# Sixteen raw weight buffers in place of nine, and every low half formed on VectorE, in an eight-core decoder layer

### What is the reference?

```
h  = RMSNorm(x)
z  = h @ W_in                      # 1024 x 2560: attention q, k, v and the RWKV-7 inputs
A  = causal sliding-window attention (window 128, ALiBi, sinks)
R  = RWKV-7 time mixing (token shift, decay, delta-rule state over all tokens before)
x  = x + concat([A, R]) @ W_out    # 1024 x 1024
x  = x + relu(RMSNorm(x) @ W_up)^2 @ W_down   # 1024 x 4096, 4096 x 1024
out = RMSNorm(x)
```

### What was edited?

Three things. The ring of raw pieces gets 16 buffers: the 7 new ones lie where nothing is live when they are filled, and `SLOTS` gives the order in which the pieces go round. To make room, the tiles of the MLP move to other addresses. All low halves of the 72 pieces are formed on DVE; `on_pool` is gone, so POOL has nothing to do after rstd but two small roots (`ss`). And chains of semaphores for the norms are merged into one each with counted steps (`rs_norm`, `x2_norm`, `fin_norm`, `vr`, `den`), which waits for the same events. The diff, cut to its core:

```diff
 RAW = 9
+EXTRA = 7
...
+SLOTS = [2, 3, 4, 5, 6, 7, 8, 9, 10, 11, 0, 1, 12, 13, 14, 15]
+def slot_of(q):
+    return q % RAW if q < N_IN else SLOTS[(q - N_IN) % len(SLOTS)]
+def loads_before(q):
+    s = slot_of(q)
+    units = sum(u % RAW == s for u in range(min(q, N_IN)))
+    return (1 <= s <= TILES) + units + max(q - N_IN, 0) // len(SLOTS)
...
-def on_pool(m):
-    return m % 3 == 2
...
+        w_raw += [at_byte(f"w_raw{RAW + i}", LATE_AT + 4 * KB4 + KB4 * i) for i in range(2)]
+        w_raw.append(at_byte(f"w_raw{RAW + 2}", LATE_AT + 13 * KB4))
+        w_raw.append(at_byte(f"w_raw{RAW + 3}", LATE_AT + 17 * KB4))
+        w_raw.append(at_byte(f"w_raw{RAW + 4}", LATE_AT + 19 * KB4))
+        w_raw += [at_byte(f"w_raw{RAW + 5 + i}", STAGE_2_END + KB4 * i) for i in range(2)]
...
         def wait_low(eng, q):
-            m = q - N_IN
-            if m < 0 or on_pool(m):
-                eng.wait_ge(low_pool, min(q + 1, N_IN) + sum(on_pool(j) for j in range(m + 1)))
-                if N_ALL <= q < N_IN:
+            if q < N_IN:
+                eng.wait_ge(low_pool, q + 1)
+                if q >= N_ALL:
                     eng.wait_ge(low_half_v, q - N_ALL + 1)
             else:
-                eng.wait_ge(low_v, sum(not on_pool(j) for j in range(m + 1)))
+                eng.wait_ge(low_v, q - N_IN + 1)
...
             def load_w(q):
-                if q >= RAW:
+                s = slot_of(q)
+                if q >= N_IN + len(SLOTS):
+                    wait_low(sp, q - len(SLOTS))
+                elif s >= RAW:
+                    sp.wait_ge(proj_full, units_done(N_ALL if s < RAW + 3 else N_IN, 2))
+                elif q >= N_IN:
+                    wait_low(sp, s + RAW * ((N_IN - 1 - s) // RAW))
+                elif q >= RAW:
                     wait_low(sp, q - RAW)
...
-            for q in range(1, N_IN + RAW):
+            for q in range(1, N_IN + len(SLOTS)):
                 load_w(q)
...
-            def split_piece(m):          # POOL
-                if on_pool(m):
-                    pool.wait_ge(w_hi_ok, m + 1)
-                    TT_(w_lo[m % RING][:], w_raw[(N_IN + m) % RAW][:], w_hi[m % RING][:].bitcast(F32), ALU.subtract)\
-                        .then_inc(low_pool, 1)
...
             def split_piece(m):          # DVE
-                if not on_pool(m):
-                    dve.wait_ge(w_hi_ok, m + 1)
-                    TT_(w_lo[m % RING][:], w_raw[(N_IN + m) % RAW][:], w_hi[m % RING][:].bitcast(F32), ALU.subtract)\
-                        .then_inc(low_v, 1)
+                dve.wait_ge(w_hi_ok, m + 1)
+                TT_(w_lo[m % RING][:], w_raw[slot_of(N_IN + m)][:], w_hi[m % RING][:].bitcast(F32), ALU.subtract)\
+                    .then_inc(low_v, 1)
```

More of the change, by code:

```diff
@@ L324, in build @@
         consts_in, x_own_in_ok, gf_in = sem("consts_in"), sem("x_own_in_ok"), sem("gf_in")
-        raw_in = [sem(f"raw_in{i}") for i in range(RAW)]
+        raw_in = [sem(f"raw_in{i}") for i in range(RAW + EXTRA)]
         wu_hi_ok, low_pool, low_v, low_half_v, w_hi_ok = (
@@ L330, in build @@
         x_sq, tr_full = sem("x_sq"), sem("tr_full")
[L331 to L332 removed]
+        rs_norm, rs_full, rs_ok = (sem(n) for n in ("rs_norm", "rs_full", "rs_ok"))
+        MEAN, ROOT, DIAG = 1, 2, 3
         h_raw_ok, h_hi_ok, h_lo_ok, h_lo_v = sem("h_raw_ok"), sem("h_hi_ok"), sem("h_lo_ok"), sem("h_lo_v")
@@ L477, in _ @@
             sp.dma_start(x2[:], x_own_in).then_inc(x_own_in_ok, 16)
-            for q in range(N_IN + RAW, N_IN + PIECES):
+            for q in range(N_IN + len(SLOTS), N_IN + PIECES):
                 load_w(q)
@@ L725, in _ @@
             act.wait_ge(fin_sum, 2)
-            A(sq[:], x2[:], ACT.Square, accum_out=ss3[:, 2:3]).then_inc(fin_sq, 1)
-            act.wait_ge(fin_root, 1)
+            A(sq[:], x2[:], ACT.Square, accum_out=ss3[:, 2:3]).then_inc(fin_norm, 1)
+            act.wait_ge(fin_norm, ROOT_2)
             act.wait_ge(fin_gain, 1)
@@ L931, in var @@
             def var(t):
-                need("rs", 1)
-                TT_(rstd8[:], var8[:], neg_half[:], ALU.pow).then_inc(done["rstd"], 1)
-            def split_piece(m):
-                if on_pool(m):
-                    pool.wait_ge(w_hi_ok, m + 1)
-                    TT_(w_lo[m % RING][:], w_raw[(N_IN + m) % RAW][:], w_hi[m % RING][:].bitcast(F32), ALU.subtract)\
-                        .then_inc(low_pool, 1)
-            def split_early(m):
-                return lambda _: split_piece(m)
+                need("vr", VAR_MEAN)
+                TT_(rstd8[:], var8[:], neg_half[:], ALU.pow).then_inc(done["vr"], 1)
             run({"proj": proj, "shifted": shifted, "mix": mix_, "zero": zero, "tanh": tanh, "li": li, "cum": cum,
                  "gs": gs_, "exps": exps, "dpe": dpe, "abk": abk, "hats": hats, "as0": decayed(0), "as1": decayed(1),
[L947 to L955, removed]
+                 "bv": bv_, "var": var})
+            root(ss3[:, 1:2], x2_norm, MEAN_2)
+            root(ss3[:, 3:4], fin_norm, MEAN_2)
         @block_.vector
@@ L1221, in den_ @@
                 need("den", 1)
-                V.reciprocal(den[:], den[:]).then_inc(done["rden"], 1)
+                V.reciprocal(den[:], den[:]).then_inc(done["den"], 1)
             def o_(t):
                 wait_full(dve, "o", t)
-                need("rden", 1)
+                need("den", 2)
                 TT_(view(flat(sc[0][:]), HEADS), view(bank("o")[:], HEADS), spread(den[:], HEAD)).then_inc(done["o"], 1)
@@ L1248, in var_ @@
                 need("ysq", 1)
-                V.tensor_reduce(var8[:], view(flat(y_sq[:]), HEADS), AX.X, ALU.add).then_inc(done["var"], 1)
-                need("var", 1)
-                V.tensor_scalar(var8[:], var8[:], 1.0 / HEAD, GN_EPS, ALU.mult, ALU.add).then_inc(done["rs"], 1)
+                V.tensor_reduce(var8[:], view(flat(y_sq[:]), HEADS), AX.X, ALU.add).then_inc(done["vr"], 1)
+                need("vr", VAR_SUM)
+                V.tensor_scalar(var8[:], var8[:], 1.0 / HEAD, GN_EPS, ALU.mult, ALU.add).then_inc(done["vr"], 1)
             def gate_(t):
@@ L1267, in yg @@
                 need("yn3", 1)
-                need("rstd", 1)
+                need("vr", VAR_ROOT)
                 TT_(yh, yh, spread(rstd8[:], HEAD)).then_inc(done["yn4"], 1)
```

57 lines of the change are left out of this document (31 added, 26 removed).

### What does the profiler show before the change?

How to read it: one execution, slowest core, us unless ns; L and a number is a source line. 1 busy time by engine, 2 the same in 40 slices (tenths; PEclk the granted TensorE clock), 3 DMA queues, 4 the chain that set the end, 5 groups by cost and what they waited for, 6 DMA issues and landing times.

```text
span 535.8 us, 14444 instructions; the slowest of 8 cores (528.5 to 535.8 us)
## 1 busy us (share of the span) xinstructions
PE 483.7 (90%) x6096; PEld 416.7 (78%) x6096; DVE 378.1 (71%) x530; ACT 226.3 (42%) x401; POOL 250.4 (47%) x222
## 2 busy tenths in 40 slices
PE   4899999999969898989898989899997799799884
PEld 3778888888958797979797979789876577577753
DVE  3936366438896987777888777756347689988993
ACT  3850010003432444444444434416424587586762
POOL 6778834114592545353545353802013355555552
PEclk9999999999989997979898979769998799999998
DMA  8891221112521000000000000100132589999941
GB/s 236 283 283 63 80 78 40 58 61 73 165 77 42 3 4 2 4 3 2 4 2 4 3 2 4 42 2 4 41 119 78 198 284 317 325 327 301 336 189 39
DMA packets 16047, 56.01 MB, mean 105 GB/s; under 512 B 2160, under 2 KB 2160, under 8 KB 15984
## 3 DMA queue, kind: packets, MB, share of 16 engines
q1 hardware_dynamic: 15984, 55.09, 31.2%
HBM read 54.56 MB, written 0.52 MB: 103 GB/s over the span
## 4 chain that ended last, share of the span: by engine, by line
PE 61%; DVE 19%; issue 7%; POOL 3%; ACT 3%; POOLq 0%; ACTq 0%; DVEq 0%
PE bank L1445 18%; PE bank L1396 15%; DVE w_lo L1057 8%; PE bank L1401 4%; PE bank L1368 4%; PE bank L1707 4%; PE bank L1710 3%; PE bank L1704 3%; PE bank L1651 2%; PE bank L1616 2%; ACT w_hi L493 2%; PE bank L1664 2%; PE bank L1641 1%; DVE XT L1182 1%; DVE xw L1084 1%
## 5 line engine op out<-in xcount | busy, mean ns | idle before, releaser
L1057 DVE TENSOR_TENSOR w_lo<-w_raw,w_hi 128x1024 fp32r<-128x1024 f32 x48 | 88.9, 1892 | 13.3 <-ACT w_hi L493 13.3
L839 POOL TENSOR_TENSOR w_lo<-w_raw,w_hi 128x1024 fp32r<-128x1024 f32 x24 | 63.3, 2637 | 66.5 <-ACT w_hi L493 66.5
L493 ACT ACTIVATE w_hi<-w_raw 128x1024 fp32r<-128x1024 f32 x72 | 75.2, 1059 | 25.5 <-PE bank L1710 24.6
L763 POOL TENSOR_TENSOR wu_lo<-w_raw,wu_hi 128x512 fp32r<-128x512 f32 (+1 forms) x20 | 44.6, 2232 | 55.7 <-ACT wu_hi L493 55.5
L493 ACT ACTIVATE wu_hi<-w_raw 128x1024 fp32r<-128x1024 f32 x20 | 21.1, 1057 | 91.7 <-PE bank L1396 68.7
L1445 PE MATMUL bank<-X,LT 64*64 64x64 f32 (+1 forms) x1280 | 48.2, 223 | 0.6 <-DVE zkv L1019 0.5
L1396 PE MATMUL bank<-h_hi,wu_hi 128*128 128x512 f32 x144 | 47.5, 393 | 0.0
L1396 PE MATMUL bank<-h_lo,wu_hi 128*128 128x512 f32 x144 | 46.9, 389 | 0.0
L1396 PE MATMUL bank<-h_hi,wu_lo 128*128 128x512 f32 x144 | 46.9, 389 | 0.0
L493 ACT ACTIVATE X<-bank 128x256 f32<-128x256 f32 x64 | 24.5, 384 | 52.1 <-PE bank L1445 49.7
L1445 PEld LDWEIGHTS bank<-X,LT 64*64 64x64 f32 x1280 | 42.9, 136 | 4.2 <-issue 1.1
(11 more groups left out here) (237 smaller groups left out, 1169.3 us busy)
## 6 DMA issues: line engine op xcount, KB each, us to landing
w_raw<-in_w_rest SPq DMA_DIRECT2D x72, 512.0 KB, 6.1
w_raw<-in_w_units SPq DMA_DIRECT2D x20, 512.0 KB, 5.1
w_raw<-in_x SPq DMA_DIRECT2D x8, 512.0 KB, 10.5
x<-in_x_own SPq DMA_DIRECT2D x1, 512.0 KB, 3.2
gf_s<-in_g_final SPq DMA_DIRECT2D x1, 512.0 KB, 7.3
out<-y_out SPq DMA_DIRECT2D x2, 256.0 KB, 2.2
w2a_s<-in_w2a SPq DMA_DIRECT2D x1, 256.0 KB, 13.3
g_s<-in_g SPq DMA_DIRECT2D x1, 256.0 KB, 14.5
```

Source lines behind the costliest of these rows:

```text
L493: return nc.scalar.activation(o, i, f, **kw)
L763: G.tensor_tensor(flat(wu_lo[n % UNIT_RING][:])[:, c], w_raw[n % RAW][:, c], flat(wu_hi[n % UNIT_RING][:])[:, c].bitcast(F32), ALU.subtrac ...
L839: return G.tensor_tensor(o, a, b, op)
L1057: return V.tensor_tensor(o, a, b, op)
```

### What were the times without the change?

| | us |
|---|---|
| median of 2 runs (542.17 and 543.6) | 542.89 |
| the profiled execution, slowest core with what lies around it | 537.55 |
| its span, slowest core (core 0) | 535.8 |
| spans of the other cores | 528.5 to 534.7 |

### What did the forecast say?

PE sets the MLP's time but waits for low halves that POOL's work delays on DVE. MLP 12.2 plus tail 2.4 gives 14.6 us less, 542.89 to 528.3 us; range 526 to 539.

### Did it help?

New time over old: 0.9731, so faster.

The changed kernel takes 527.03 us (median of 11 runs, 523.64 to 539.93), the kernel before 542.22 us (median of 10, 537.7 to 552.03). The ratio is 0.9731, 95% interval 0.9683 to 0.9779: 2.7% faster, 14.6 us of 542.22. It is taken only from the executions in which no die lagged behind at a lower granted clock, which is why it is not the quotient of the two medians (they lie 15.2 us apart). The profiled execution took 521.36 us; its slowest core is core 1.

A forecast was written before the change was run, and what follows sets the result against it.

The forecast's parts named there:

- The MLP: Last quarter: PE's waits for DVE's low halves vanish, 105.7 us becomes 93.5, 12.2 us won.
- price of 2.2 us: MLP before the change: a POOL low half of 2.4 us takes about 2.2 us away from DVE.
- DVE alone: MLP: DVE can carry all low halves, 21.1 us of work per 16 pieces where PE needs 22.9.
- Rival 3: MLP: DVE too slow above 1.28 us a low half, 554 us at 1.68; chance 0.08 including other mishaps.
- The tail: Before the MLP: yc done 1.58 us earlier, x added earlier too, 2.4 us won together.
- The low half of piece 2: Start of the tail: on DVE it delays `m_lo` by 1.2 us, costed at nothing.
- The loads: MLP transfers: sixteen buffers hold at 1.68 us a piece, 3 us to spare; nine would need 1.51.
- Rival 1: TensorE's clock falls to 0.81 in the MLP and eats the gain: 537.3 or 541.4 us; chance 0.30.
- the slow first pieces: Start of the MLP: pieces 8 and 9 at half clock cost 1.9 us extra, and this stays.
- The median: Whole kernel: the median stays 5 us above the profiled execution, so 542.89 - 14.6 = 528.3 us.
- faster: Outcome below 532.0 us: the full gain's case plus a fifth of the short-DMA case, chance 0.53.
- The span: Core 0, whole kernel: from 535.8 to 521.2 us, 14.6 less.

The follow-up runs named there:

- r16_pool: The changed kernel with sixteen raw buffers, but every third low half back on POOL: 541.88 us, ratio 0.9987 to the kernel before.
- pool_tt: The changed kernel plus a two-operand POOL subtraction nobody waits for, at every third MLP piece from piece 14 (20 in all): 558.39 us, one run.
- pad384: The changed kernel plus a 128x384 DVE addition in scratch behind each low half from piece 11 on: 542.28 us, one run.
- r9_dve: The changed kernel with nine raw buffers in place of sixteen, all low halves on DVE: 536.3 us, ratio 0.9863 to the kernel before.
- r12_dve: The changed kernel with twelve raw buffers in place of sixteen, all low halves on DVE: 534.14 us, 4 runs.
- pad128: The changed kernel plus a 128x128 DVE addition in scratch behind each low half from piece 11 on: 527.88 us, one run.
- tail_order: The changed kernel with piece 5's low half moved behind the yc operations and piece 10's behind the additions and norm: 524.26 us, ratio 0.968 to before.
- pool_copy: The changed kernel plus a one-operand 128x1024 POOL copy nobody waits for, at every third MLP piece from piece 14: 546.9 us, one run.

### Why was the prediction right?

**The MLP.** Predicted 93.5 us on a core at full clock, 12.2 won; measured 93.3. The cause, interference of POOL with DVE and not the ring, is shown from both sides: taking POOL's share away in the change removes the waits, giving it back (`r16_pool`) restores them, and giving POOL unrelated work (`pool_tt`) brings more of them. The prediction's price of 2.2 us for a POOL low half of 2.4 is what `pool_tt` shows, and so is its reading that the two engines hardly work at the same time: the second waits until the first has ended.

**DVE alone.** Predicted 21.1 us of work in 22.9; by the after trace it is 16 x 1.16 + 2.35 = 20.9. This count leaves 2.0 us in 16 pieces, 0.12 a piece; the two pads put the slack at 0.13 to 0.15. Rival 3's slope was 6.4 us for each 0.1 us beyond the 1.28 that a piece may cost; `pad384`, at 1.61 a piece, gives 18.5 / 3.3 = 5.6, on 61 pieces in place of 64.

**The tail.** Predicted 1.58 for yc and 2.4 in all; measured 6.66 - 5.13 = 1.53, and 2.5 to the addition into x from 15.8 to 13.2. On core 1, which the page after shows, it was 14.87 from the variance to the addition; its granted clock was 0.50 from 408.8 to 412.2. The cores with 16.4 before have such a stretch too (core 1 there from 407.1 to 410.5), and against these it won 1.5. The prediction counted on core 0, which had none at this place, so on the slowest cores of the two pages the tail won less than it said. The low half of piece 2 was costed at nothing. It delays `m_lo` by 1.1 us, where 1.2 was predicted; the masked product behind it in DVE's queue starts 4.19 us after the state sum of this step (386.32 to 390.51), before 4.44 (387.90 to 392.34), so it even gained a little.

**The loads.** Predicted to hold with sixteen buffers and to be short with nine. Right in both; the nine cost 1.4 to 3.6 us in the MLP, of the 1 to 4 expected. That the trace's 313 to 346 GB/s are a limit and not merely the demand was left open in the prediction; `r9_dve` shows that at 311 to 343 the DMA is full and late.

**The clock.** Rival 1's mechanism is real, though not the likeliest case: a core at 0.81 with all low halves on DVE lasts 105.3 to 105.5 us in the MLP (`r12_dve`, cores 0 and 1; `pad128`, cores 6 and 7), where it lasted 105.7 and 106.0 before. Such a core gains hardly anything but the tail. The profiled execution, 521.36 us, has no such core. But in the four slowest of the 11 runs on record (530.2, 533.6, 535.9 and 539.9 us) the slowest core is one of a pair, 6 and 7 or once 4 and 5, with mean clocks of 0.886 to 0.908 where every other core has 0.93 or more. So low-clocked cores do set the time there, as rival 1 has it, and the forecast held for the median because the other seven runs lie below 529 us. Whether the clock was low in the MLP or, as on cores 6 and 7 of `r12_dve` (168 to 330 us), in the scan, is not on record for these runs.

**What was off.** One part of a term: the slow first pieces, 1.9 us, "this stays". It stayed on seven cores (419.08 to 423.50 is 4.42 where 2.75 is usual, 1.7) but not on core 6, and `tail_order` takes it away everywhere. The median came from a difference: profiled execution and median lie 5.3 us apart before, 5.7 after, so that assumption carried only 0.3 us of error, without a cause for the gap being known. The chances that were said to make up "faster" add to 0.54, not 0.53.

**How much was luck.** The span was predicted at 521.2 and is 519.7. Between the slowest cores of the two pages, 16.1 us went as follows: the MLP 12.4 (predicted 12.2), the tail from the variance to the MLP's first row 19.12 - 17.77 = 1.35 (predicted 2.4), and 2.46 because the variance starts at 401.31 in place of 403.77, less 0.1 at the end. These 2.46 are not of the change: over the eight cores the variance starts at 396.5 to 403.8 before and at 396.2 to 403.2 after. On that pair of cores a tail that won less than forecast and an earlier start nearly made up for each other. Over all eight cores the tail to the MLP's first row lasts 19.1 us in the mean before and 16.75 after, 2.4 less.

### What carries over to other kernels?

Before dividing elementwise work between VectorE and GpSimd, look in the trace for operations of VectorE that grow while GpSimd runs: here a GpSimd operation of 2.4 us spared VectorE 1.2 us and took 2.2 from it, so the help was worth less than nothing, and taking it away won 12 us. Count at the same time what stands close behind the bound that is lifted: the DMA was next, with nine buffers it would have kept 1.4 to 3.6 us of the gain, and the deeper ring belongs to the change for that reason alone. And on an engine with a fixed order, work that can wait is put behind the row that the critical engine waits for.

### What was not expected of the hardware?

A one-operand copy on GpSimd also slows VectorE, by 0.8 us, and is itself slowed from 1.04 to about 2.0 us (once, at 457.14 on core 1 of `pool_copy`, to 6.4 us, beside five low halves of the usual length). In both cases the loss is a wait for the other engine's whole operation (the low half ends 1.08 us after the copy, 453.64 to 454.72), not a lower speed.

In every kept trace the granted clock of 0.81 comes to cores in pairs, 0 and 1, 2 and 3, or 6 and 7: in `r12_dve` cores 0 and 1 hold it through the MLP while 2 and 3 of the same die stay at 1.00. A stretch of core 0 there, same columns as above:

```profile
430.00:515.00 85.00, 85.00 (x339) 71.13 (x338) 69.32 (x62) 59.53 (x64) 0.00 (x0) 0.81 0.80 267
```

A whole die can be low as well: one execution of the kernel before, 570.23 us, of which no trace was kept, has mean clocks of 0.79 to 0.81 on cores 4 to 7 and 0.93 to 0.96 on cores 0 to 3.

The Trainium skill ("TensorE: Matmul & The Clock Gate", section "Seeing it yourself") has the whole die fall once three of its cores run dense matmuls. The figure agrees, and the extent does in that one execution. In the traces it does not: in `r12_dve` two cores fall and two go on, all four with PE busy throughout from 430 to 510, and the measurement decides. That `pad384` and `r16_pool` had no core at 0.81 in the MLP in their one profile each, and `r9_dve`, `r12_dve` and `pad128` had two, is too little to say what brings it on.
